# Delta-rule queries and keys kept channel-major and unscaled, with lengths and beta as biases and row factors

## The chip, the cores and the metric

The kernel runs on one core of a Trainium2 chip. The metric is the device time of one launch in microseconds. A profiled execution gives the trace from which all rows of this document come.

## The reference, cut to what matters

One inference step of a two-layer encoder for two request groups, 2048 prompt positions and 64 sample positions, all in fp32. Layer 0 is latent attention beside a matrix memory. Layer 1, which the change touches, is a gated delta rule with eight heads of 128 channels:

```python
def l2norm(x):
    return x * lax.rsqrt(jnp.sum(x * x, axis=-1, keepdims=True) + EPS)
...
    q, k, v = split_cols(jax.nn.silu(conv), (G_HEADS * G_DK, G_HEADS * G_DK, G_HEADS * G_DV))
    q = l2norm(split_heads(q, G_HEADS, G_DK)) * (G_DK ** -0.5)
    k = l2norm(split_heads(k, G_HEADS, G_DK))
...
    decay = jnp.exp(jnp.where(incl, G[..., :, None] - G[..., None, :], -jnp.inf))
    A = beta[..., :, None] * jnp.einsum('bhlk,bhsk->bhls', k, k) * decay * strict
    rhs = jnp.concatenate([beta[..., None] * v, (beta * jnp.exp(G))[..., None] * k], axis=-1)
    sol = lax.linalg.triangular_solve(A + jnp.eye(L, dtype=jnp.float32), rhs,
                                      left_side=True, lower=True, unit_diagonal=True)
```

The projection of the layer is h @ w_in (1024 to 3072 channels of q, k and v, 16 of decay and beta, 1024 of z), followed by a causal convolution of width 4 and a SiLU.

## The kernel before

The program is a chain of phases, each with its own blocks of instructions for the five engines: setup, project_a, project_past, attend, mlstm (layer 0), then project_c, local and recur (layer 1). The change touches setup, these last three and build, which lays out what stays in SBUF.

**project_c** (L1487 to L1843) makes the projection channel-major: a block is one head's 128 channels for one round of positions. There are five rounds, the sample tile (64 positions) and four of 512 prompt positions, and 24 blocks in each (8 q, 8 k, 8 v heads). A block is eight fp32 products on PE into a PSUM bank (L1693, 16 records), ACT's copy into xb (L1747), POOL's copies of the three columns before it and after it (L1658, L1661), the four taps on DVE (L1810, L1812), ACT's tanh (L1751) and DVE's SiLU (L1820) into sl. The turn of a block makes it token-major: four transposes on PE (L1708) into tok, and for q and k the squares with accumulation on ACT (L1765), the mean on DVE (L1826), a power on POOL (L1666), and the scaled copy on DVE into ts (L1831); for v a plain copy by ACT (L1774). SP stores ts to the scratch tensor qkv (L1628). Items of other kinds (norm, x, z, ab) make the normalised input and the z and decay columns.

All engines walk one list of items, each doing its own part of an item before it goes on. The list is written by put_block:

```python
            while len(late) > (2 if r <= 1 else 1):
                work.append(late.pop(0))
```

So in the second to fourth prompt round the order is block b+1, turn b, block b+2, turn b+1. In the first prompt round the blocks of the sample tile are woven in, and a turn stands two blocks behind its own block.

**local** (L1848 to L2429) does what needs no state, per tile of 128 positions (two chunks): SP loads q and k token-major (qk, 1 MB, L1970); POOL scales k by the root of beta (kp, L2280; the root is one power over all tiles, L2264), PE transposes both (L2086), ACT evacuates them (L2192), SP stores them as g_kT and g_qT for the recurrence (L1976, L1978). PE forms the decays from POOL's masked gm (L2284, L2093), ACT their Exp into M (L2200); PE the products of keys with keys and with queries (L2079), DVE the negated, decayed matrix nA (L2333) and the masked scores aT (L2343, with POOL's mu, L2292). nA is stored (L1983) and its 32x32 diagonal blocks are gathered from there, a head to a partition (L1994), inverted in batches of four tiles by DVE (L2351 to L2366), sent back (L2023 loads the inverse's blocks), and nA itself is loaded again for the two upper levels of the inverse on PE (L2105 to L2139), which trail by LAG = 9 tiles. PE, ACT, DVE and POOL each have an order written out by hand; SP's one queue has gather, next_levels, store_turned, load, store_levels and store_products in a fixed order per tile.

**recur** (L2432 to L2798) walks the 17 tiles one after the other: SP loads kT, qT, TT, aT, k and v, z and x two buffers deep (L2535), PE makes the products with the state (L2594) and the output projection (L2612), POOL scales k and v (L2696, L2699), DVE and ACT do the rest.

## Time and profile before

| what | us |
|---|---|
| median of three runs (lowest, highest) | 4374.23 (4369.23, 4382.79) |
| the profiled execution | 4370.64 |
| its span | 4368.7 |
| PE busy in the span | 3961.8 (91%) |
| DVE, ACT, POOL busy | 1761.5, 1090.5, 570.2 |
| project_c, from 2430 to 3522 | 1092 |
| local, from 3522 to 3919 | 397 |
| recur, from 3919 to the end | 450 |

The span is the time from the first to the last instruction in the trace, the profiled execution's time lies around it. Busy times are sums over an engine's instructions. The bounds of the phases are read from the first and the last instruction of their lines. PEclk is the share of full speed that was granted to PE: 1.00 is 2.4 GHz, 0.50 is 1.2 GHz.

### The profile page before, as it was taken

How to read it: one execution, taken by the hardware profiler on the slowest of the kernel's cores; microseconds unless marked ns; L12 is line 12 of the kernel's file. 1: busy time of each engine (PE TensorE's matmuls, PEld its weight loads, DVE VectorE, ACT ScalarE, POOL GpSimd, SP SyncE). 2: the span in 40 equal slices, each digit the busy share in tenths (PEclk: the TensorE clock that was granted, in tenths of full speed). 3: DMA queues.
4: the chain of work that ended last, by engine and by line, in shares of the span. 5: the costliest groups of instructions: out<-in, count | busy, mean ns of one | idle time of the engine just before them, and what ended most of it. 6: DMA issues, size and time to landing. Idle time of an engine off the chain costs nothing. (4 is left out here: it accounts for less than half of the span.)

```text
span 4368.7 us, 48058 instructions
## 1 busy us (share of the span) xinstructions
PE 3961.8 (91%) x17721; PEld 2284.6 (52%) x17721; DVE 1761.5 (40%) x3171; ACT 1090.5 (25%) x2867; POOL 570.2 (13%) x689
## 2 busy tenths in 40 slices
PE   6999999997889999989999599999999958757998
PEld 2555555553355555555555355545454447655665
DVE  0222222222245555434443254344444437534564
ACT  1111111110134444311111222332332223311222
POOL 0000000000000000000000111111111166304542
PEclk9999999998779999978888699999999978858999
DMA  7211111115431000032211511111111147846552
GB/s 269 72 51 51 51 51 48 48 44 180 123 88 32 18 23 13 11 118 62 77 58 51 187 32 35 47 46 44 46 41 34 36 165 246 259 144 259 203 196 101
DMA packets 278887, 399.30 MB, mean 91 GB/s; under 512 B 79095, under 2 KB 188610, under 8 KB 274346
## 3 DMA queue, kind: packets, MB, share of 16 engines
q1 hardware_dynamic: 240198, 344.55, 23.9%
q0 software_dynamic: 7536, 26.09, 2.0%
q10 hardware_dynamic: 30964, 26.13, 1.9%
q8 instruction: 120, 1.97, 0.2%
q14 instruction: 69, 0.57, 0.0%
HBM read 246.98 MB, written 149.72 MB: 91 GB/s over the span
## 5 line engine op out<-in xcount | busy, mean ns | idle before, releaser
L382 PE MATMUL a_bank<-a_w_in,a_hT 128*128 128x512 f32 (+5 forms) x2176 | 779.7, 514 | 5.6 <-ACT a_qT L521 3.4
L1693 PE MATMUL d_bank<-d_hT,d_w_in 128*128 128x512 f32 (+1 forms) x1920 | 731.8, 536 | 6.3 <-ACT d_hT L1736 6.3
L382 PEld LDWEIGHTS a_bank<-a_w_in,a_hT 128*128 128x128 f32 (+1 forms) x2176 | 383.5, 187 | 374.8 <-issue 319.6
L1693 PEld LDWEIGHTS d_bank<-d_hT,d_w_in 128*128 128x128 f32 x1920 | 339.6, 196 | 347.9 <-issue 347.9
L876 PE MATMUL c_ps<-c_kT,c_q 96*128 96x512 f32 (+5 forms) x688 | 306.7, 581 | 21.2 <-DMA c_kT<-scratch_kT 10.0
L1699 PE MATMUL d_bank<-d_w_in,d_hT 128*128 128x512 f32 (+3 forms) x816 | 277.6, 491 | 0.0
L1232 PE MATMUL m_bank<-m_w_out,m_mixT 128*128 128x512 f32 (+1 forms) x544 | 269.0, 652 | 1.3 <-ACT m_mixT L1340 1.3
L1812 DVE SCALAR_TENSOR_TENSOR d_cv<-d_xb,k_wconv,d_cv 128x512 f32<-128x512 f32 (+1 forms) x360 | 237.0, 658 | 12.8
L2612 PE MATMUL r_bank<-r_w_out,r_mixT 128*128 128x512 f32 (+1 forms) x544 | 236.3, 592 | 2.1 <-ACT r_mixT L2651 2.1
L1007 DVE TENSOR_REDUCE c_part<-c_ps 128x1 f32<-128x1024 f32 (+9 forms) x144 | 137.7, 960 | 185.9 <-PE c_ps L876 183.6
L975 ACT ACTIVATE c_prob<-c_ps,c_negmax 128x1024 f32<-128x1024 f32 (+8 forms) x208 | 176.9, 852 | 134.8 <-DVE c_negmax L1011 86.5
L889 PE MATMUL c_pst<-k_consts,c_prob 128*128 128x128 f32 (+1 forms) x1160 | 200.2, 290 | 9.7 <-DVE c_probT L952 6.0
L876 PEld LDWEIGHTS c_ps<-c_kT,c_q 96*128 96x128 f32 (+1 forms) x688 | 125.5, 200 | 154.7 <-issue 133.6
L911 PE MATMUL c_pso<-c_probT,c_v 128*64 128x128 f32 (+1 forms) x2320 | 205.9, 294 | 0.2 <-DVE c_probT L952 0.2
L1699 PEld LDWEIGHTS d_bank<-d_w_in,d_hT 128*128 128x128 f32 (+1 forms) x816 | 136.4, 199 | 116.8 <-issue 116.4
L1232 PEld LDWEIGHTS m_bank<-m_w_out,m_mixT 128*128 128x128 f32 (+1 forms) x544 | 110.3, 209 | 139.2 <-issue 138.2
L889 PEld LDWEIGHTS c_pst<-k_consts,c_prob 128*128 128x128 f32 (+1 forms) x1160 | 135.1, 147 | 83.1 <-issue 52.1
L1810 DVE TENSOR_SCALAR d_cv<-d_xb,k_wconv 128x512 f32<-128x512 f32 (+1 forms) x120 | 52.8, 440 | 308.5 <-ACT d_xb L1747 297.2
L959 ACT ACTIVATE c_probT<-c_pst 128x512 f32<-128x512 f32 (+3 forms) x172 | 94.1, 547 | 322.8 <-PE c_pst L889 322.6
L2612 PEld LDWEIGHTS r_bank<-r_w_out,r_mixT 128*128 128x128 f32 (+1 forms) x544 | 100.4, 187 | 125.8 <-issue 123.6
L1751 ACT ACTIVATE d_th<-d_cv 128x512 f32<-128x512 f32 (+1 forms) x120 | 66.6, 555 | 372.4 <-DVE d_cv L1812 372.4
L911 PEld LDWEIGHTS c_pso<-c_probT,c_v 128*64 128x64 f32 x2320 | 123.5, 142 | 57.1 <-issue 50.9
(344 smaller groups left out, 4889.6 us busy)
## 6 DMA issues: line engine op xcount, KB each, us to landing
scratch_qkv<-d_ts SPq DMA_DIRECT2D x96, 256.0 KB, 2.2
l_qk<-scratch_qkv SPq DMA_DIRECT2D x17, 1024.0 KB, 7.4
r_kv<-scratch_qkv SPq DMA_DIRECT2D x17, 1024.0 KB, 5.7
p_wada<-in_a_w_ada SPq DMA_DIRECT2D x3, 4096.0 KB, 27.0
b_wada<-in_c_w_ada ACTq DMA_DIRECT2D x3, 4096.0 KB, 24.1
d_w_in<-in_c_w_in SPq DMA_DIRECT2D x6, 2048.0 KB, 13.4
scratch_g_kT<-l_kT SPq DMA_DIRECT2D x17, 512.0 KB, 3.2
scratch_g_qT<-l_qT SPq DMA_DIRECT2D x17, 512.0 KB, 4.3
```

The lines of the kernel that those rows point to most:

```text
L382: mm = nc.tensor.matmul(o[:n, 0:w], hT[u][:, k, :n], w_in[:, k, c0:c0 + w], start=(k == 0), stop=(k == KD - 1))
L876: mm = nc.tensor.matmul(ps[:n, o:o + b - a], q[k % 2][:, h, :n], kT[:, h, col0[t] + a:col0[t] + b], start=True, stop=True)
L889: mm = nc.tensor.transpose(pst[c % 2][:w, j % 4, :n], prob[s % 2][:n, j * P:j * P + w], ident[:n, :n])
L911: mm = nc.tensor.matmul(pso[k % 2][u * DV:(u + 1) * DV, h0 // 2, :n], v[:w, col0[t] // P + j, (h0 + u) * DV:(h0 + u + 1) * DV], probT[(2 * ...
L959: return nc.scalar.activation(out, src, ACT.Copy)
L975: nc.scalar.activation(prob[s % 2][:n, c0:c1], ps[:n, o:o + c1 - c0], ACT.Exp, bias=negmax[:n, s % 2:s % 2 + 1], accum_out=sums[at(t) % 2] ...
L1007: nc.vector.tensor_reduce(part[:n, s % 2, i:i + 1], ps[:n, o:o + c1 - c0], AXX, ALU.max).then_inc(part_max, 1)
L1232: mm = nc.tensor.matmul(o[:n, :], mixT[:, k, :n], w_out[:, k, half * 512:(half + 1) * 512], start=(k == 0), stop=(k == KD - 1))
L1693: mm = nc.tensor.matmul(o[:, 0:w.w], w_in[:, k, w.a * P:(w.a + 1) * P], hT[w.r % 2][:, k, 0:w.w], start=(k == 0), stop=(k == KD - 1))
L1699: mm = nc.tensor.matmul(o[:n, 0:width], hT[w.r % 2][:, k, w.a * P:w.a * P + n], w_in[:, k, c0:c0 + width], start=(k == 0), stop=(k == KD - 1))
L1812: ins = nc.vector.scalar_tensor_tensor(cv[:, 0:w.w], xb[u][:, j:j + w.w], tap[j], cv[:, 0:w.w], ALU.mult, ALU.add)
L2612: mm = nc.tensor.matmul(o[:n, :], mixT[:, k, :n], w_out[:, k, half * 512:(half + 1) * 512], start=(k == 0), stop=(k == KD - 1))
```

## The change

Queries and keys leave the projection as they come out of the SiLU, channel-major and without being scaled: SP stores sl itself as g_qT and g_kT. Queries are no longer transposed. Keys and values still are, unscaled, for the recurrence. The sums of squares come from PE: POOL squares sl, PE multiplies each 128 columns of the squares with eight columns of ones, and DVE copies the sums to a small table, ss. The turn's place in the list of items is the same.

In the local stage the reciprocal lengths and beta enter as a bias of the Exp that makes M, one instruction per head, and as factors (nk, bk, eq) that the recurrence takes for its scaling of v, k and its variance. The stage loads g_kT and g_qT; the scaling of k, the transposes, their evacuations, their stores and the power are gone. nA stays in SBUF, eleven tiles deep, and only its diagonal blocks are stored (g_D, four stores per tile with runs of 32 numbers), to be gathered with one load. The scores are copied out of PSUM by ACT and masked by POOL, where DVE did both. aT and the inverse (TT) are stored and loaded in two parts, without the quarter that is zero; the recurrence clears that quarter once. The zero padding of the sample tile moves into setup. The diff, cut to its core:

```diff
+            sp.wait_ge(zero_set, 1)
+            for name in ("g_kT", "g_qT"):
+                sp.dma_start(sc[name][TS][:, :, DEC:P], zero[:, :, :]).then_inc(pad_stored, 16)
+            for j in range(2, 6):
+                sp.dma_start(sc["qkv"][SEQ + DEC:SEQ + P, j * 512:(j + 1) * 512].rearrange("p (h d) -> p h d", d=64),
+                             zero[0:64, :, :]).then_inc(pad_stored, 16)
+            sp.wait_ge(pad_stored, 16 * 6)
...
-                u = w.k % 2
                 t0 = ROUNDS[w.r][0]
-                sp.wait_ge(turned_out[u], w.k // 2 + 1)
-                dst = sc["qkv"][t0 * P:t0 * P + w.w, w.a * P:(w.a + 1) * P]
-                sp.dma_start(dst.rearrange("(j p) c -> p j c", p=w.n), ts[u][:w.n, 0:w.tiles, :]).then_inc(st_t[u], 16)
+                if w.a < 2 * GH:
+                    u = w.k % 2
+                    sp.wait_ge(silu_done, w.k + 1)
+                    dst = sc["g_qT" if w.a < GH else "g_kT"][t0:t0 + w.tiles, :, w.a % GH, 0:w.n]
+                    sp.dma_start(dst.rearrange("j c n -> c j n"),
+                                 sl[u][:, 0:w.w].rearrange("c (j n) -> c j n", n=w.n)).then_inc(st_s[u], 16)
+                if w.a >= GH:
+                    u = w.v % 2
+                    sp.wait_ge(turned_out[u], w.v // 2 + 1)
+                    dst = sc["qkv"][t0 * P:t0 * P + w.w, w.a * P:(w.a + 1) * P]
+                    sp.dma_start(dst.rearrange("(j p) c -> p j c", p=w.n), ts[u][:w.n, 0:w.tiles, :]).then_inc(st_t[u], 16)
...
-                    m = w.tiles
-                    pool.wait_ge(q_mean, w.q + 1)
-                    nc.gpsimd.tensor_tensor(ss[:w.n, 8:8 + m], ss[:w.n, 4:4 + m], K["expo"][:w.n, 0:m],
-                                            ALU.pow).then_inc(q_rstd, 1)
+                    pool.wait_ge(silu_done, w.k + 1)
+                    if w.q >= 1:
+                        pool.wait_ge(summed, w.q)
+                    nc.gpsimd.tensor_tensor(sq[:, 0:w.w], sl[w.k % 2][:, 0:w.w], sl[w.k % 2][:, 0:w.w], ALU.mult).then_inc(squared, 1)
...
+                    if w.a >= GH:
+                        u = w.v % 2
+                        pe.wait_ge(silu_done, w.k + 1)
+                        if w.v >= 2:
+                            pe.wait_ge(turned_out[u], w.v // 2)
+                        for j in range(w.tiles):
+                            mm = nc.tensor.transpose(tok[u][:n, j, :], sl[w.k % 2][:, j * n:(j + 1) * n], ident)
+                        mm.then_inc(turned[u], 1)
+                    if w.a < 2 * GH:
+                        pe.wait_ge(squared, w.q + 1)
+                        if w.q >= 1:
+                            pe.wait_ge(sums_out, w.q)
+                        else:
+                            pe.wait_ge(past_set, 1)
+                        if tails:
+                            pe.wait_ge(tail_out, tails)
+                        c0 = 256 + w.q % 2 * 32
+                        for j in range(w.tiles):
+                            mm = nc.tensor.matmul(psc[:n, c0 + 8 * j:c0 + 8 * j + 8], sq[:, j * n:(j + 1) * n], ones[:, 0:8],
+                                                  start=True, stop=True)
+                        mm.then_inc(summed, 1)
...
-                elif w.kind == "turn":
-                    u = w.k % 2
-                    act.wait_ge(turned[u], w.k // 2 + 1)
-                    if w.a < 2 * GH:
-                        if w.q >= 1:
-                            act.wait_ge(q_mean, w.q)
-                        for j in range(w.tiles):
-                            ins = nc.scalar.activation(junk[:n, 0:P], tok[u][:n, j, :], ACT.Square,
-                                                       accum_out=ss[:n, j:j + 1])
-                            if j < w.tiles - 1:
-                                ch.link(ins)
-                        ins.then_inc(squared, 1)
-                        act.wait_ge(squared, w.q + 1)
-                    else:
-                        if w.k >= 2:
-                            act.wait_ge(st_t[u], 16 * (w.k // 2))
-                        nc.scalar.activation(ts[u][:n, 0:w.tiles, :], tok[u][:n, 0:w.tiles, :], ACT.Copy).then_inc(turned_out[u], 1)
+                elif w.kind == "turn" and w.a >= GH:
+                    u = w.v % 2
+                    act.wait_ge(turned[u], w.v // 2 + 1)
+                    if w.v >= 2:
+                        act.wait_ge(st_t[u], 16 * (w.v // 2))
+                    nc.scalar.activation(ts[u][:n, 0:w.tiles, :], tok[u][:n, 0:w.tiles, :], ACT.Copy).then_inc(turned_out[u], 1)
...
-                    u, m = w.k % 2, w.tiles
-                    dve.wait_ge(squared, w.q + 1)
-
-                    nc.vector.tensor_scalar(ss[:n, 4:4 + m], ss[:n, 0:m], EPS, float(GD) if w.a < GH else 1.0,
-                                            ALU.add, ALU.mult).then_inc(q_mean, 1)
-                    dve.wait_ge(q_rstd, w.q + 1)
-                    if w.k >= 2:
-                        dve.wait_ge(st_t[u], 16 * (w.k // 2))
-                    nc.vector.tensor_tensor(ts[u][:n, 0:m, :], tok[u][:n, 0:m, :],
-                                            ss[:n, 8:8 + m].unsqueeze(2).broadcast_to([n, m, P]),
-                                            ALU.mult).then_inc(turned_out[u], 1)
+                    t0, m, c0 = ROUNDS[w.r][0], w.tiles, 256 + w.q % 2 * 32
+                    dve.wait_ge(summed, w.q + 1)
+                    nc.vector.tensor_copy(K["ss"][:n, t0:t0 + m, w.a],
+                                          psc[:n, c0:c0 + 8 * m].rearrange("p (j e) -> p j e", e=8)[:, :, 0]).then_inc(sums_out, 1)
...
-            work += [("E", a), ("KT", a + 1), ("QT", a + 1), ("KK0", a), ("KK1", a), ("qk", a)]
+            work += [("E", a), ("KK0", a), ("KK1", a), ("qk", a)]
         for i in range(TILES - LAG):
             a = i + LAG
-            more = a + 1 < TILES
-            work += [("X32", i), ("E", a), ("TT32", i)] + [("KT", a + 1)] * more + [("X64", i)] + [("QT", a + 1)] * more + \
-                    [("KK0", a), ("TT64", i), ("KK1", a), ("qk", a)]
+            work += [("X32", i), ("E", a), ("TT32", i), ("KK0", a), ("X64", i), ("KK1", a), ("TT64", i), ("qk", a)]
...
+                sp.dma_start(kT[u][:, :, :], sc["g_kT"][t]).then_inc(kT_in[u], 16)
+                sp.dma_start(qT[u][:, :, :], sc["g_qT"][t]).then_inc(qT_in[u], 16)
...
-                sp.dma_start(sc["g_nA"][TL[i]], nA[u][:, :, :]).then_inc(st_nA[u], 16)
-                used(sp, "qk1", i)
-                sp.dma_start(sc["g_aT"][TL[i]], aT[u][:, :, :]).then_inc(st_aT[u], 16)
+                for r in range(NB):
+                    sp.dma_start(sc["g_D"][t][r * GH:(r + 1) * GH, :].rearrange("h (s i) -> s h i", i=SQ),
+                                 nA[i % DEEP][quarter(r), :, quarter(r)]).then_inc(st_D[u], 16)
+                sp.wait_ge(aT_ready, 2 * i + 2)
+                sp.dma_start(sc["g_aT"][t][0:64], aT[u][0:64, :, :]).then_inc(st_aT[u], 16)
+                sp.dma_start(sc["g_aT"][t][64:128, :, 64:128], aT[u][64:128, :, 64:128]).then_inc(st_aT[u], 16)
...
-                sp.wait_ge(st_nA[i % 2], 16 * (i // 2 + 1))
-                for r in range(NB):
-                    m = j * 32 + r * 8
-                    sp.dma_start(B[b % 2][m:m + 8, 0:SQ * SQ].rearrange("p (s i) -> p s i", i=SQ),
-                                 sc["g_nA"][TL[i], quarter(r), :, quarter(r)].rearrange("s h i -> h s i")).then_inc(B_in[b % 2], 16)
+                sp.wait_ge(st_D[i % 2], 64 * (i // 2 + 1))
+                sp.dma_start(B[b % 2][j * 32:(j + 1) * 32, 0:SQ * SQ], sc["g_D"][TL[i]]).then_inc(B_in[b % 2], 16)
...
-                sp.dma_start(nAr[v][:, :, :], sc["g_nA"][TL[i]]).then_inc(lv_in[v], 16)
...
-                    nc.scalar.activation(M[i % 2][:, heads(c), :], view(o), ACT.Exp).then_inc(free, 1)
+                    for h in range(4):
+                        ins = nc.scalar.activation(M[i % 2][:, 4 * c + h, :], o[:, h * P:(h + 1) * P], ACT.Exp,
+                                                   bias=lb[:, TL[i], 4 * c + h:4 * c + h + 1])
...
+            def scores(i):
+                for c in GR:
+                    o, free = take(act, f"qk{c}", i)
+                    if i >= 1:
+                        act.wait_ge(aT_ready, 2 * (i - 1) + c + 1)
+                    nc.scalar.activation(qs[:, heads(c), :], view(o), ACT.Copy).then_inc(free, 1)
...
-            nc.gpsimd.tensor_tensor(root[:, :, :].rearrange("p t h -> p (t h)"), bt[:, :, :].rearrange("p t h -> p (t h)"),
-                                    half[:, :], ALU.pow).then_inc(root_ready, 1)
...
-                nc.gpsimd.tensor_tensor(kp[u][:, :, :], qk[u][:, 1], over_rows(root[:, t, :]), ALU.mult).then_inc(kp_ready, 1)
...
+            def scores(i):
+                u = i % 2
+                for c in GR:
+                    used(pool, f"qk{c}", i)
+                    pool.wait_ge(mu_ready, 2 * i + c + 1)
+                    if c == 0 and i >= 2:
+                        pool.wait_ge(st_aT[u], 32 * (i // 2))
+                    nc.gpsimd.tensor_tensor(aT[u][:, heads(c), :], qs[:, heads(c), :], mu[:, heads(c), :],
+                                            ALU.mult).then_inc(aT_ready, 1)
...
-            def attended(i):
-                u = i % 2
-                for c in GR:
-                    o, free = take(dve, f"qk{c}", i)
-                    dve.wait_ge(mu_ready, 2 * i + c + 1)
-                    if c == 0 and i >= 2:
-                        dve.wait_ge(st_aT[u], 16 * (i // 2))
-                    nc.vector.tensor_tensor(aT[u][:, heads(c), :], view(o), mu[:, heads(c), :], ALU.mult).then_inc(free, 1)
...
+                for src, dst, got in (("g_TT", TT, TT_in), ("g_aT", aT, aT_in)):
+                    sp.dma_start(dst[u][0:64, :, :], sc[src][t][0:64]).then_inc(got[u], 16)
+                    sp.dma_start(dst[u][64:128, :, 64:128], sc[src][t][64:128, :, 64:128]).then_inc(got[u], 16)
...
-                nc.vector.tensor_scalar(ms[:, GH:2 * GH], ms[:, 0:GH], 1.0 / GD, EPS, ALU.mult, ALU.add).then_inc(o_mean, 1)
+                nc.vector.scalar_tensor_tensor(ms[:, GH:2 * GH], ms[:, 0:GH], 1.0 / GD, K["eq"][:, t, :],
+                                               ALU.mult, ALU.add).then_inc(o_mean, 1)
```

The parts not shown rename semaphores, declare and place tensors in SBUF, and change the small parameter work of local (the logarithm of the lengths on ACT, nk and bk as Exp) and of recur (wk from bk, vb from nk).

## Rows read from the trace of the kernel before

**Rows 1.** Windows: stretch, us, busy PE PEld DVE ACT POOL, PEclk, DMA, GB/s.

```profile
2830.00:3522.00 692.00, 686.95 (x1998) 333.63 (x1997) 310.24 (x513) 204.82 (x638) 83.35 (x200) 1.00 0.13 41
3554.00:3809.00 255.00, 201.95 (x1914) 173.03 (x1912) 174.77 (x200) 85.74 (x162) 143.88 (x92) 0.86 0.80 257
3809.00:3919.00 110.00, 61.59 (x976) 60.15 (x976) 38.87 (x53) 24.72 (x47) 0.00 (x0) 0.50 0.44 134
```

**Rows 2.** Timeline of one block and the turn of the block before it.

```profile
3102.53 7.03 PE L1693 MATMUL d_bank<-d_hT,d_w_in 128*128 128x512 f32 x16
...
3109.40 0.60 PE L1708 MATMUL d_tok<-k_consts,d_sl 128*128 128x128 f32 x4
...
3109.60 0.60 ACT L1747 ACTIVATE d_xb<-d_bank 128x512 f32<-128x512 f32 x1 [5.87 <-PE d_bank L1693]
...
3109.83 4.46 PE L1693 MATMUL d_bank<-d_hT,d_w_in 128*128 128x512 f32 x10
3110.26 0.19 POOL L1661 COPY d_past<-d_xb 128x3 f32<-128x3 f32 x1 [8.46 <-ACT d_xb L1747]
3110.33 0.49 DVE L1810 TENSOR_SCALAR d_cv<-d_xb,k_wconv 128x512 f32<-128x512 f32 x1 [5.42 <-ACT d_xb L1747]
...
3110.85 2.33 DVE L1812 SCALAR_TENSOR_TENSOR d_cv<-d_xb,k_wconv,d_cv 128x512 f32<-128x512 f32 x3
...
3113.88 0.69 DVE L1820 SCALAR_TENSOR_TENSOR d_sl<-d_th,d_cv 128x512 f32<-128x512 f32 x1 [0.70 <-ACT d_th L1751]
```

**Rows 3.** Waits between 2430 and 3522 us: us in total, times, longest.

```profile
PE d_tok L1708 <- DVE d_sl L1820: 2.9, 1, 2.9
```

**Rows 4.** Single lines of POOL: ns min/median/max, first and last start.

```profile
L2292 POOL TENSOR_TENSOR l_mu<-l_M,k_consts x34: 1262/1272/4797, 3564.7 to 3798.8; 128x512 f32<-128x512 f32 x34
...
L2709 POOL TENSOR_TENSOR r_Sd<-r_S,k_sx x34: 1031/1036/2024, 3933.5 to 4311.4; 128x512 f32<-128x512 f32 x34
```

**Rows 5.** Timeline of the recurrence, POOL beside DVE.

```profile
4111.92 1.91 POOL L2696 TENSOR_TENSOR r_ke<-r_kv,r_wk 128x1024 f32<-128x1024 f32 x1
...
4112.44 2.47 DVE L2749 SCALAR_TENSOR_TENSOR r_yo<-r_x,r_fs,r_g_fin 128x1024 f32<-128x1024 f32 x1
...
4113.78 2.88 POOL L2699 TENSOR_TENSOR r_vb<-r_kv,k_root 128x1024 f32<-128x1024 f32 x1
```

**Rows 6.** Timeline of the local stage, products of eight columns.

```profile
3567.46 0.73 PE L2096 MATMUL l_bank<-k_gg,k_consts 128*128 128x8 f32 x6
```

**Rows 7.** Windows of 3 us in the local stage.

```profile
3592.00:3595.00 3.00, 1.36 (x11) 1.03 (x11) 2.93 (x6) 1.24 (x3) 1.14 (x2) 1.00 0.50 206
3604.00:3607.00 3.00, 0.48 (x4) 0.44 (x4) 2.93 (x5) 0.09 (x1) 2.42 (x2) 0.98 0.35 145
3607.00:3610.00 3.00, 3.00 (x15) 2.82 (x14) 3.00 (x4) 1.79 (x3) 2.19 (x2) 0.50 0.71 283
```

**Rows 8.** Timeline, PE after a wait in the local stage.

```profile
3606.52 0.83 PE L2086 MATMUL l_bank<-k_consts,l_kp 128*128 128x128 f32 x4 [3.06 <-DVE l_nA L2333]
```

**Rows 9.** Local stage: timeline, a wait, landings of L2023, a DVE line.

```profile
3529.43 22.10 POOL L2264 TENSOR_TENSOR k_root<-l_bt,l_half 128x136 f32<-128x136 f32 x1 [4.27 <-DVE k_gg L2315]
...
3563.32 0.69 DVE L2333 SCALAR_TENSOR_TENSOR l_nA<-l_bank,l_M 128x512 f32<-128x512 f32 x1 [30.84 <-PE l_bank L2079]
...
3581.31 1.29 DVE L2333 SCALAR_TENSOR_TENSOR l_nA<-l_bank,l_M 128x512 f32<-128x512 f32 x2
...
3669.01 1.28 DVE L2333 SCALAR_TENSOR_TENSOR l_nA<-l_bank,l_M 128x512 f32<-128x512 f32 x2
...
3809.18 1.29 DVE L2333 SCALAR_TENSOR_TENSOR l_nA<-l_bank,l_M 128x512 f32<-128x512 f32 x2
...
DVE l_prod L2351 <- DMA l_B<-scratch_g_nA: 35.7, 4, 15.4
...
DMA to landing us min/median/max: 1.8/2.1/3.3
...
L2343 DVE TENSOR_TENSOR l_aT<-l_bank,l_mu 128x512 f32<-128x512 f32 x34 | 21.9, 681 | 2.2 <-POOL l_mu L2292 1.8 <-PE l_bank L2079 0.4
```

More of the change, by code:

```diff
@@ L2299, in _ @@
                 nc.gpsimd.memset(Tc[v][:, :, :], 0.0).then_inc(cleared, 1)
+            pool.wait_ge(par_d, 3)
+            sources(0)
             for a in range(TILES):
+                if a + 1 < TILES:
+                    sources(a + 1)
                 masks(a)
-                if a + 2 < TILES:
-                    keys(a + 2)
+                scores(a)
         @block.vector
@@ L2847, in build, with keep, run @@
-        for phase in (local, recur):
-            with nc.cleanup_on_exit():
-                phase(nc, io, sc, K)
+        T1 = NT + 1
+        def keep(stack, shapes):
+            for name, shape in shapes.items():
+                K[name] = stack.enter_context(nc.sbuf_tensor("k_" + name, shape, F32))
+        def run(*phases):
+            for phase in phases:
+                with nc.cleanup_on_exit():
+                    phase(nc, io, sc, K)
+        keep(ctx, {"consts": [P, len(CONST_NAMES), P], "cols": [P, 83], "wconv": [P, 96], "silu_c": [P, 16],
+                   "shift": [P, 2, KD, 2], "scale": [P, 2, KD, 2], "g_gout": [P, GD], "a_log": [P, GH], "dt_b": [P, GH],
+                   "abb": [P, T1, 16], "ss": [P, T1, 16], "expo": [P, 16]})
@@ L2853, in shape_tables @@
+        run(local, recur)
 def shape_tables():
```

273 lines of the change are left out of this document (117 added, 156 removed).

## The prediction

> **What bounds the kernel now.** I read the table of stretches first, then the timeline of one block, the waits, and single instructions for prices. The change touches the last three phases. In the projection of layer 1 PE is the bound: of 692 us it is busy 687 at clock 1.00, DVE 310, ACT 205, POOL 83, DMA at 0.13 [rows 1]. The local stage has three regimes: a start in which nothing can run before a POOL instruction of 22 us has made the square roots [rows 9], tiles with DVE and POOL busy in 175 and 144 of 255 us at a DMA share of 0.80, and a tail of 110 us at clock 0.50 [rows 1].
>
> [Rows 2] show one block of the projection. PE ends block b+1 at 3109.40 (call it X), does four transposes for the turn of block b until X+0.43, and starts the next block at 3109.83. It hardly ever waits at a turn: one wait of 2.9 us in the whole phase [rows 3]. The reason is in the order: turn b stands behind block b+1 in the list that all engines walk, and what PE needs for it (the SiLU of b) came from DVE 5.2 us after block b's end, inside the 7.03 us of block b+1. Everything else about a turn (squares, sums, roots, scaling) ran on ACT, DVE and POOL, after PE and beside it.
>
> **Projection, the squares.** The change moves the sum of squares of queries and keys onto PE (four products with a ones matrix of eight columns), and these need POOL's 128x512 square of b first. POOL walks the same list: the square of b stands behind its tail copy of block b+1, which waits for ACT's copy of b+1 out of PSUM, which waits for PE to end b+1. So PE must stop at every wide turn until this chain has run. From [rows 2]: ACT copies from X+0.20 to X+0.80, POOL's tail copy ends at X+1.05, the square could start at X+1.15. DVE starts its tap L1810 at X+0.93 and holds until X+1.42. [Rows 5] show what POOL and DVE do to each other: POOL takes 1.91 us for a 128x1024 product and 2.88 for the next of the same shape that starts while a DVE instruction runs; each waits for the other's whole instruction. So I take the start at X+1.42. No row has POOL squaring 128x512 from one tile; the two nearest are 1.27 us (L2292, two full operands) and 1.03 (L2709, one broadcast) [rows 4]. I take 1.27, as both operands are full: end at X+2.69. Then 0.1 for the semaphore (in rows 2 POOL follows ACT's end by 0.06, DVE by 0.13), and the sums: four fp32 products are eight records, and six records of the same shape took 0.73 us [rows 6], so 0.97. The next block starts at X+3.76 and not at X+0.43: 3.3 us per wide turn. Keys still have their transposes, queries not; both lie inside the wait. There are 64 such turns (16 heads of q and k in each of four rounds): 64 x 3.3 = 211 us. From below: square of 1.03 not held by DVE, 2.8 x 64 = 179. From above: the square loses to the first L1812 as well (0.8 us more), 4.1 x 64 = 262. The 16 narrow turns (64 columns) of the sample tile share the pattern; three lie in the phase's start; the rest have short copies and squares: 13 x 1.1 = 14 (0 to 21).
>
> **Projection, the rest.** ACT loses the squares with accumulation, DVE a mean and a scaling of 128x512, POOL the small powers; DVE gains a copy of four sums. None of this was on PE's path, so it is worth nothing. The queue of SP gets 128 wide stores in place of 96 (keys are stored twice, in two layouts); at a DMA share of 0.13 and with two blocks until a buffer is needed again, nothing.
>
> **The clock.** A PE that stops may come back slower. [Rows 7]: in one stretch of 3 us PE was busy 1.36 and stayed at 1.00; in another it was busy 0.48, behind a wait of 3.06 us [rows 8], and the next 3 us ran at 0.50 (1.2 GHz). At half speed from 3606.52 or from 3607 to 3610 a fall costs 1.74 or 1.5 us; I take 1.65. The new stop, 2.3 to 2.8 us with light work around it, lies between the two. I take a fall in half of the 64 cycles: 53 us (0 to 106). The Trainium skill ("TensorE: Matmul & The Clock Gate", What's actually happening) says that the half rate is the default and that an idle array goes back to it; by that alone the sum would have the whole 106, while the first of rows 7 shows a gap that cost nothing.
>
> **Local stage.** Removed: the load of q and k token by token, keys scaled on POOL, 16 transposes and four evacuations per tile, two stores of 512 KB, the store and the reload of the full negated product (only its diagonal blocks go out), the power. Added: keys and queries loaded turned (2 x 512 KB), eight Exp of 128x128 with a bias for two of 128x512, ACT's copy of the scores and POOL's product with the mask in place of DVE's. ACT, 86 of 255 us busy [rows 1], covers its part (four copies of 0.60 us less, two more, and about 1 us for the Exp). By stages: the start loses the power's 22.1 us and 3 of scaling and transposing ahead of the first DVE product at 3563.32 [rows 9]: -25. From tile 0 to tile 1 (3563.32 to 3581.31) transposes went through the chain: -4. Tiles 1 to 8 run at (3669.01-3581.31)/7 = 12.5 us with DVE as the bound; DVE's L2343, 21.9 us over 34, is 1.28 per tile: 7 x 1.28 = -9. Tiles 8 to 16 run at (3809.18-3669.01)/8 = 17.5 us [rows 9]: there SP's queue stands behind landings (DVE waited 35.7 us in four waits for the gathered blocks). With far fewer bytes I take 14 us, about halfway to DVE's pace of 11.2: -28 (0 to -48). The tail is PE at half clock with its loads: -4. Sum -70 (-30 to -100). SP has a new wait, for POOL's product, in front of the store of aT; the loads of the tile after next and the next gather stand behind it, a tile's time ahead of need. The stores of diagonal blocks write runs of 128 bytes. Reading such runs takes 2.1 us to land [rows 9]; I add nothing. The Trainium skill ("DMA: Bandwidth & Descriptors", Specifications) says that transfers under 512 B are done as read-modify-write below line rate; no run here shows its price for a store, and if it doubled a landing the estimate would be 2.1 us at each of five batches, inside the bounds.
>
> **Setup and recurrence.** The six padding stores stand in the setup behind its weight loads, and the phase ends with PE's work on these weights, which covers them. Without that cover they would cost a landing, 2 to 3 us by the nearest row [rows 9]. The recurrence does the same products on PE; two of its loads are split in two and move a quarter less, each fetched a tile ahead: nothing, within 2 us either way, the price of one landing.
>
> **Sum.** 211 + 14 + 53 - 70 = +208 us on the profiled execution's 4370.64 us (span 4368.7), which lies 3.6 below the median 4374.23: forecast 4582 us.
>
> **Rivals.**
> - R1, the clock falls at every stop: 53 more, 4635. For it: the stop is nearer to 3.06 than to 1.6 us. Against: the transposes and sums break it up. 0.20.
> - R2, the square goes behind the first L1812: 64 x 0.8 = 51 more, 4633. DVE issues its next tap 0.03 us after the last [rows 2]; but in rows 5 the waiting engine did get in. 0.12.
> - R3, the local stage doesn't shorten, since POOL becomes its bound: masks and sources, now with the scores, are 6 products of 1.27 us per tile, 7.6 alone and near 12 when each waits for DVE. Only the start is won: 40 less gain, 4622. 0.10.
> - R4, the other side: PE finds the square done. Silu b ends 5.2 us after its block, so 2.3 us before X (0.43 and 7.03 less 5.2 [rows 2]), enough for 1.27, so if POOL came to the square ahead of block b+1's tail copy the price would be the sums alone: for queries 0.97-0.43, for keys 0.97, 64 x 0.75 = 48. With -70: 4374.2-22 = 4352. It decides on which of the two POOL reaches first; the list puts the tail copy first. 0.07.
>
> **How the numbers follow.** The forecast has 0.50, a result near zero 0.01. About 0.3% (13 us) is what a measurement of this kernel can tell from no change. Only R4 is faster: 0.07; same 0.01; slower 0.92. Low end: 179 + 0 + 0 - 100 is +79, with 3.6 above the profiled one 4457, so 4458. High end: R1 with R2 would be 4686, and a local stage that gains only 50 makes 4706. R4 and sums beyond both ends leave 2 in 10 out.
>
> **What would show it.** Right: in the waits of the projection PE waits for POOL's square some 64 times, 2.2 to 2.8 us each; blocks follow each other at 10.3 to 10.8 us instead of 7.5; PE's busy time is near 0.75 with a clock below 1.00; the projection lasts 1290 to 1370 us (1092 now); POOL's square starts 1.1 to 1.5 us after PE's block end. The first product of the local stage comes about 25 us sooner, and the stage lasts 325 us, not 396. Wrong: no wait of PE at turns (R4), clock 1.00 throughout (then 53 less), or tiles of the local stage with POOL busy all the time (R3).

## The result, and the profile after

The changed kernel takes 4644.92 us (median of 4 runs, 4639.32 to 4648.59) against 4374.89 (4 runs, 4369.23 to 4382.79): 1.0615 times as long, with an interval from 1.0595 to 1.0635. The profiled execution took 4646.06 us, its span is 4644.4, 275.7 longer than the span before. By stages, from the first and last instruction of their lines:

| stretch | before | after | difference | forecast |
|---|---|---|---|---|
| start to the first block product of the projection | 2443.7 | 2436.7 | -7.0 | 0 |
| first to last block product (L1693, now L1722) | 1069.2 | 1381.9 | +312.7 | +278 |
| to DVE's first product of the local stage | 50.4 | 25.1 | -25.3 | -25 |
| DVE's first to its last product there | 246.5 | 237.3 | -9.2 | -41 |
| to the end (tail of the local stage, recurrence) | 558.9 | 563.4 | +4.5 | -4 |

The first line is made of phases that the change leaves alone, but for six stores: in the profiles of all kernels of this study it lies between 2436.7 and 2450.7, and the kernel before lies inside that, at 2443.7. So it says how far two traces differ there for no reason that was found.

As in the prediction, a wide turn is one of 512 positions and a narrow turn one of the sample tile's 64. The next rows are one block of the projection in the changed kernel where the clock is full, from its timeline (ACT's copy is L1791 now, POOL's tail copy L1689, the square L1695, DVE's taps L1843 and L1845, the sums L1750).

```profile
3568.47 0.60 ACT L1791 ACTIVATE d_xb<-d_bank 128x512 f32<-128x512 f32 x1 [6.27 <-PE d_bank L1722]
3569.12 0.19 POOL L1689 COPY d_past<-d_xb 128x3 f32<-128x3 f32 x1 [16.75 <-ACT d_xb L1791]
3569.20 0.49 DVE L1843 TENSOR_SCALAR d_cv<-d_xb,k_wconv 128x512 f32<-128x512 f32 x1 [5.82 <-ACT d_xb L1791]
3569.39 1.19 POOL L1695 TENSOR_TENSOR d_sq<-d_sl 128x512 f32<-128x512 f32 x1
3569.72 2.98 DVE L1845 SCALAR_TENSOR_TENSOR d_cv<-d_xb,k_wconv,d_cv 128x512 f32<-128x512 f32 x3
...
3570.63 1.06 PE L1750 MATMUL d_psc<-k_consts,d_sq 128*128 128x8 f32 x8 [2.20 <-POOL d_sq L1695]
...
3571.55 7.11 PE L1722 MATMUL d_bank<-d_hT,d_w_in 128*128 128x512 f32 x16
...
3580.86 1.06 PE L1750 MATMUL d_psc<-k_consts,d_sq 128*128 128x8 f32 x8 [2.20 <-POOL d_sq L1695]
```

They answer to [rows 2]. With X set 0.20 ahead of ACT's copy, as it lies there, X is 3568.27. The square starts at X+1.12, just behind POOL's tail copy, the sums at X+2.36, the next block at X+3.28: PE stood still for 2.2 us, as the list says it must. From sums to sums a turn takes 3580.86-3570.63 = 10.23 us. Before, it took 3109.83-3102.53 = 7.30 from block to block [rows 2], since the transposes begin while the block's last product still runs. A wide turn costs 2.93 us more. Where the clock falls, the timeline reads:

```profile
3300.24 1.86 PE L1750 MATMUL d_psc<-k_consts,d_sq 128*128 128x8 f32 x8 [2.21 <-POOL d_sq L1695]
...
3301.95 9.68 PE L1722 MATMUL d_bank<-d_hT,d_w_in 128*128 128x512 f32 x16
...
3313.83 1.79 PE L1750 MATMUL d_psc<-k_consts,d_sq 128*128 128x8 f32 x8 [2.21 <-POOL d_sq L1695]
```

The sums and about half of the block run at half speed, 1.86 and 9.68 us instead of 1.06 and 7.11, and the turn takes 3313.83-3300.24 = 13.59: a fall costs 3.36 us more. How much of the time, the windows tell (columns as in [rows 1]). The kernel before, in three stretches that end at the first transposes of a round's first tile, and the same stretches of the changed kernel, with the local stage's tiles 1 to 8, 8 to 16 and its tail behind:

```profile
2481.00:2854.00 373.00, 365.19 (x1253) 196.01 (x1254) 167.06 (x359) 107.93 (x369) 52.85 (x147) 0.96 0.13 39
2854.00:3095.00 241.00, 241.00 (x707) 117.38 (x706) 108.59 (x181) 75.65 (x233) 30.32 (x72) 1.00 0.14 44
3095.00:3513.00 418.00, 418.00 (x1204) 201.95 (x1203) 186.98 (x308) 118.95 (x374) 47.77 (x117) 1.00 0.12 39
```

```profile
2481.00:2997.00 516.00, 453.91 (x1390) 244.53 (x1391) 163.28 (x326) 82.00 (x195) 63.70 (x146) 0.83 0.10 33
2997.00:3315.00 318.00, 286.18 (x800) 142.69 (x801) 107.14 (x165) 57.28 (x112) 38.97 (x72) 0.90 0.12 40
3315.00:3818.00 503.00, 450.42 (x1377) 224.32 (x1378) 181.06 (x277) 88.21 (x165) 62.52 (x114) 0.99 0.12 39
...
3864.40:3944.80 80.40, 54.62 (x318) 45.91 (x318) 68.51 (x62) 24.10 (x69) 65.79 (x37) 0.81 0.58 155
3944.80:4081.00 136.20, 116.76 (x1184) 100.14 (x1185) 79.10 (x94) 49.51 (x129) 60.43 (x46) 0.72 0.59 144
4081.00:4196.00 115.00, 63.91 (x1016) 62.23 (x1014) 36.95 (x50) 25.59 (x49) 6.05 (x9) 0.51 0.37 87
```

The stretches hold 21, 16 and 27 wide turns and grew by 143, 77 and 85 us. At 2.93 a turn, 62, 47 and 79 of that are the stops with their sums. In the last stretch there is hardly anything else and the clock is 0.99. In the second it is 0.90, and in the first, which has the sample tile's blocks woven in, 0.83. By the granted clock in the trace, it falls 24 times in the first stretch (twice in the kernel before) and 14 times in the other two, with their 43 wide turns (in the kernel before not once). In the first stretch the narrow turns wait too; groups of PE by form, and the first two and the fourth narrow turn in the timeline:

```profile
L1750 PE MATMUL d_psc<-k_consts,d_sq 128*128 128x8 f32 x512 | 77.0, 277 | 127.2 <-POOL d_sq L1695 127.2
...
L1750 PE MATMUL d_psc<-k_consts,d_sq 128*64 128x8 f32 x32 | 6.0, 261 | 30.0 <-POOL d_sq L1695 30.0
...
2465.05 0.38 PE L1750 MATMUL d_psc<-k_consts,d_sq 128*64 128x8 f32 x2 [6.43 <-POOL d_sq L1695]
...
2481.01 0.38 PE L1750 MATMUL d_psc<-k_consts,d_sq 128*64 128x8 f32 x2 [10.38 <-POOL d_sq L1695]
...
2501.02 0.38 PE L1750 MATMUL d_psc<-k_consts,d_sq 128*64 128x8 f32 x2 [1.02 <-POOL d_sq L1695]
```

The 64 wide turns waited 127.2 us for the square, 1.8 to 2.2 each, where [rows 3] had 2.9 in one wait. Of the 30.0 us of the 16 narrow ones, 16.8 are the first two, in the start of the phase; the other 14 waited 13.2 us, 0.9 each.

### The profile page after: what moved, and what is told of

Same layout as the page of the kernel before. It is cut to its first block and busy times, and to the rows that moved or that the text cites. A ratio compares the mean times of both kernels' runs of the same rounds, so it can differ in the third digit from the quotient of the medians.

```text
span 4644.4 us, 47688 instructions
## 1 busy us (share of the span) xinstructions
PE 4120.8 (89%) x17857; PEld 2372.2 (51%) x17857; DVE 1728.9 (37%) x3060; ACT 1013.4 (22%) x2433; POOL 593.4 (13%) x709
## 5 line engine op out<-in xcount | busy, mean ns | idle before, releaser
L1722 PE MATMUL d_bank<-d_hT,d_w_in 128*128 128x512 f32 (+1 forms) x1920 | 786.3, 568 | 4.5 <-ACT d_hT L1780 4.5
L1722 PEld LDWEIGHTS d_bank<-d_hT,d_w_in 128*128 128x128 f32 x1920 | 364.0, 210 | 372.2 <-issue 372.0
L1728 PE MATMUL d_bank<-d_w_in,d_hT 128*128 128x512 f32 (+3 forms) x816 | 316.6, 543 | 0.0
L1845 DVE SCALAR_TENSOR_TENSOR d_cv<-d_xb,k_wconv,d_cv 128x512 f32<-128x512 f32 (+1 forms) x360 | 279.1, 775 | 12.9
L1843 DVE TENSOR_SCALAR d_cv<-d_xb,k_wconv 128x512 f32<-128x512 f32 (+1 forms) x120 | 52.9, 441 | 562.6 <-ACT d_xb L1791 554.3
L1750 PE MATMUL d_psc<-k_consts,d_sq 128*128 128x8 f32 (+1 forms) x544 | 83.0, 276 | 157.3 <-POOL d_sq L1695 157.3
L1728 PEld LDWEIGHTS d_bank<-d_w_in,d_hT 128*128 128x128 f32 (+1 forms) x816 | 150.3, 217 | 140.2 <-issue 140.1
L1791 ACT ACTIVATE d_xb<-d_bank 128x512 f32<-128x512 f32 (+1 forms) x120 | 62.6, 522 | 549.1 <-PE d_bank L1722 536.6
L1750 PEld LDWEIGHTS d_psc<-k_consts,d_sq 128*128 128x128 f32 (+1 forms) x544 | 75.6, 214 | 195.8 <-POOL d_sq L1695 195.8
## 6 DMA issues: line engine op xcount, KB each, us to landing
d_w_in<-in_c_w_in SPq DMA_DIRECT2D x6, 2048.0 KB, 13.1
```

Source lines behind the costliest of these rows:

```text
L1722: mm = nc.tensor.matmul(o[:, 0:w.w], w_in[:, k, w.a * P:(w.a + 1) * P], hT[w.r % 2][:, k, 0:w.w], start=(k == 0), stop=(k == KD - 1))
L1728: mm = nc.tensor.matmul(o[:n, 0:width], hT[w.r % 2][:, k, w.a * P:w.a * P + n], w_in[:, k, c0:c0 + width], start=(k == 0), stop=(k == KD - 1))
L1750: mm = nc.tensor.matmul(psc[:n, c0 + 8 * j:c0 + 8 * j + 8], sq[:, j * n:(j + 1) * n], ones[:, 0:8], start=True, stop=True)
L1845: ins = nc.vector.scalar_tensor_tensor(cv[:, 0:w.w], xb[u][:, j:j + w.w], tap[j], cv[:, 0:w.w], ALU.mult, ALU.add)
```

## The experiments

Times are medians; the kernel before lay at 4372 to 4376 beside them.

**e1, the square ahead of the tail copy.**

```diff
                     nc.gpsimd.tensor_copy(xb[u][:, 0:3], ends).then_inc(headed, 1)
+                    if w in early:
+                        square(early[w])
...
-                elif w.kind == "turn" and w.a < 2 * GH:
+                elif w.kind == "turn" and w in wide and w not in early.values():
+                    square(w)
```

> Edit: on POOL, the square of block b stands ahead of the tail copy of block b+1 (rival R4's order), everything else as in the changed kernel. Theory (the place of the square in POOL's list makes PE's stop, and the stop makes the clock fall): PE's 64 stops of 2.2 us vanish, the clock of the projection goes back to 1.00, a block follows the last in 7.03+0.97 us for queries and 7.03+0.97+0.43 for keys; the projection loses about 260 us, total 4385 us (4370 to 4410). Rival (thin products of eight columns are by themselves too little work to hold the clock): stops vanish but falls remain, 64 x 2.2 = 141 less, about 4505. Rival (POOL's square is no cheaper there, since DVE holds it up or it starts too late): stops of over 0.5 us remain, over 4550.

4449.77 us, 1.0174 [1.015, 1.0198] of before: 195 less than the changed kernel, 65 above what I expected. Its timeline in the third round, two turns of the first round, and what the sums (L1760) waited for in total, their weight loads counted with them:

```profile
3306.04 1.04 POOL L1676 TENSOR_TENSOR d_sq<-d_sl 128x512 f32<-128x512 f32 x1 [3.79 <-DVE d_sl L1868]
...
3316.68 0.60 PE L1748 MATMUL d_tok<-k_consts,d_sl 128*128 128x128 f32 x4
...
3317.11 0.96 PE L1760 MATMUL d_psc<-k_consts,d_sq 128*128 128x8 f32 x8
...
3317.93 7.11 PE L1732 MATMUL d_bank<-d_hT,d_w_in 128*128 128x512 f32 x16
...
2517.14 0.30 PE L1760 MATMUL d_psc<-k_consts,d_sq 128*64 128x8 f32 x2 [2.66 <-DVE k_ss L1873]
...
2538.34 0.35 PE L1760 MATMUL d_psc<-k_consts,d_sq 128*64 128x8 f32 x2 [2.66 <-DVE k_ss L1873]
...
  POOL d_sq L1676: 38.0, 8
  DVE k_ss L1873: 32.2, 13
```

In the later rounds the theory holds: POOL has the square ready ahead of need (10 us in the rows shown, 2.3 in the turn before them), and the sums follow the transposes without a stop. Of the 64 wide turns two still wait, 1.05 us each; with the first two narrow ones (6.1 and 10.4 us) they make up the waits for POOL, 18.6 us of PE's products. The second and third stretch are 13.7 and 20.5 us longer than before over 43 turns, 0.80 each (R4's price was 0.75). The order of POOL's list made the stop. The first stretch, with the first round, stayed 73 us longer than before, which makes most of the 65 us. There a second wait came up behind the first: 13 times PE waits for DVE to copy the previous sums out of the bank, 2.66 us in the rows shown, because in that round a narrow block of 2 us stands between two turns and DVE's copy stands behind a whole block of DVE's own work.

**e1b, DVE's copy of the sums ahead of the SiLU**, on top of e1.

```diff
                     ins.then_inc(convolved, 1)
+                    if w in early:
+                        sums(early[w])
                     dve.wait_ge(tanhed, w.k + 1)
```

> Edit: e1_square_early, and DVE copies the sums of block b out of PSUM between the taps and the SiLU of block b+1, not after the SiLU. In e1 PE waits 13 times 2.0 to 2.7 us (31 us) for that copy in the first prompt round, where narrow turns follow wide ones closely, and the clock there is 0.87. Theory (a second wait of the same kind, for DVE's copy, stood behind the wait for the square; the last turn's sums have to leave the bank first): the waits fall below 0.8 us, the clock there rises, 30 to 45 us less than e1 (4450), about 4412. Rival (the first round is slow for the narrow products themselves): under 10 us less than e1.

4411.42 us, 38 less than e1, as expected. Of the waits for that copy this is left:

```profile
  DVE k_ss L1838: 14.1, 13
```

That is 1.1 us each on the mean, so not below the 0.8 expected; the mean clock of the first stretch rose from 0.91 in e1 to 0.94.

**e2, the stop filled with work.**

```diff
+                        if w.tiles == 4 and w.a < 2 * GH:
+                            for j in range(14):
+                                nc.tensor.transpose(tok[u][:, j % 4, :], w_in[:, 0, 0:P], ident)
...
+                    if w.a < GH and w.tiles == 4:
+                        pe.wait_ge(turned_out[0], sum(1 for y in tokens if y.v % 2 == 0 and y.k < w.k))
+                        for j in range(18):
+                            nc.tensor.transpose(tok[0][:, j % 4, :], w_in[:, 0, 0:P], ident)
```

> Edit: the changed kernel, and in each of the 64 wide turns PE makes 18 (queries) or 14 (keys) transposes of a constant into a bank that is free then, ahead of its wait for the square; nothing reads them. The stop stays as long as it was, but PE works through it (18 x 0.109 = 2.0 us). Theory (of the 313 us that the projection grew, 64 x 2.77 = 177 are the stop and about 120 are blocks run at half clock after it): the clock stays near 1.00, 100 to 130 us less, about 4530. Rival (the falls come from elsewhere, or the cycles are long for another reason): no gain, 4640 to 4660, blocks of 9.7 us remain.

4561.54 us, 83 less than the changed kernel, under the 100 to 130 expected. One filled stop, and the three stretches:

```profile
3307.55 1.69 PE L1739 MATMUL d_tok<-k_consts,d_w_in 128*128 128x128 f32 x14
...
3309.92 1.06 PE L1757 MATMUL d_psc<-k_consts,d_sq 128*128 128x8 f32 x8 [0.24 <-POOL d_sq L1695]
...
2482.00:2950.00 468.00, 441.63 (x1733) 254.44 (x1733) 162.48 (x325) 81.73 (x195) 64.69 (x147) 0.93 0.12 36
2950.00:3238.00 288.00, 284.06 (x1061) 156.65 (x1060) 107.32 (x166) 57.32 (x112) 39.11 (x73) 1.00 0.14 44
3238.00:3735.00 497.00, 490.40 (x1800) 268.21 (x1801) 181.58 (x277) 88.17 (x165) 62.55 (x114) 1.00 0.13 40
```

PE now waits 0.24 us for the square, the sums run at full speed, and the clock is 1.00 in the second and third stretch, 0.93 in the first, where the narrow turns were not filled. The stretches are 95, 47 and 79 us longer than before, against 143, 77 and 85. In the last two that is the wide turns alone, 16 and 27 x 2.93 = 47 and 79. (The 2.77 and 177 of the expectation take a turn before as 7.46 us.) So e2 gave back 48+30+6 = 84 us of half clock. Some is left in its first stretch: 0.07 of 468 us, 33, against 0.04 of 373, 15, in the kernel before. That is 18 more, an estimate that takes PE as busy throughout. So the half clock cost about 102 us, the wide turns 64 x 2.93 = 188, and 95-62-18 = 15 in the first stretch, with 7 between the first block product and its start at 2481, are left for the narrow turns. That makes 312 of the 312.7.

**e3, the scores back on DVE.** In the local stage, DVE's product from PSUM (the removed function attended) takes the place of ACT's copy, POOL's product and SP's wait for it:

```diff
                 solve(a)
                 decayed(a)
+                attended(a)
```

> Edit: the changed kernel with the masked scores made as before the change, by DVE straight from PSUM, without ACT's copy, POOL's product and SP's wait for POOL. Theory (the local stage's tiles 8 to 16 did not get shorter because scores go through ACT and POOL, with masks and sources queued behind): tiles 8 to 16 fall from 135 to about 115 us, tiles 1 to 8 grow by 7 x 1.28 = 9, total 10 to 15 us less. Rival (PE at half clock sets tiles 8 to 16): no gain there, total 0 to 10 us more.

4656.69 us, 12 more than the changed kernel; its tiles 8 to 16 took 136.5 us (135.6 in the changed kernel), tiles 1 to 8 89.1 (80.3). The path of the scores was not what held the late tiles: the theory, which had them at 115, falls. How far such a figure can be trusted, the profiles of e1, e1b, e2, e5 and e6 show, whose local stage is the changed kernel's: their tiles 8 to 16 took from 129.2 (e1b) to 139.3 us (e6). In the early ones the difference is near 9 us, so moving 1.28 us a tile from DVE to POOL was worth what was forecast, 7 x 1.28 = 9.

**e4, the transposes put back as work for PE.**

```diff
+                    turns("KK0", i, kT[u])
                     products("KK0", i, kT[u], kT[u])
                 elif name == "KK1":
+                    turns("KK1", i, kT[u])
```

> Edit: the changed kernel, with 16 transposes of the keys per tile of the local stage put back on PE ahead of the products of keys, into the same banks, overwritten by the products; nothing reads them (that is PE's share of the removed work, without loads, scaling, evacuations and stores). Theory (without these transposes PE is idle longer between its steps and falls to half clock: 0.72 in tiles 8 to 16, 0.85 before): clock back to 0.80 or more, total the same within 5 us or up to 15 less, though PE has 17 x 1.75 = 30 us more to do. Rival (PE is bound by the amount of its work there): 15 to 30 us more. Rival (PE does not matter there): same within 5 us at a clock unchanged.

4678.21 us, but in a range from 4652 to 4687: the projection, which is the same program there, took 1410 us in its profile, not 1382, so it met more falls (1378 to 1382 us in e3, e7 and e8, which share that program too). The stage itself, first to last product of DVE, took 234.3 us, not 237.3, and its late tiles 132.5 in this window:

```profile
3980.00:4114.00 134.00, 114.48 (x1350) 99.40 (x1350) 81.54 (x95) 51.45 (x131) 65.93 (x49) 0.87 0.61 148
```

The clock went from 0.72 to 0.87 and the tiles stayed within what the same program shows. So the removed transposes had kept PE at speed. That PE's speed doesn't matter for these tiles is not shown: the edit also gave PE 16 transposes a tile ahead of the products that DVE waits for, and the higher clock may have paid for them.

**e7, six stores per tile issued by ACT.**

```diff
-                if a < TILES:
-                    store_products(a)
...
+                    act.dma_start(sc["g_D"][TL[i]][r * GH:(r + 1) * GH, :].rearrange("h (s i) -> s h i", i=SQ),
+                                  nA[i % DEEP][quarter(r), :, quarter(r)]).then_inc(st_D[i % 2], 16)
+                if i >= 1:
+                    store_scores(i - 1)
```

> Edit: the changed kernel; in the local stage ACT issues the four stores of diagonal blocks (after its copies of the scores) and, one tile later, the two stores of the masked scores; SP's queue loses six of its issues per tile and its wait for POOL. Theory (tiles 8 to 16 are set by SP's queue: issues of 0.45 to 0.8 us each, behind waits for POOL and for PE's last product): tiles 8 to 16 fall from 136 to 115 us or less, total 20 us less than the changed kernel. Rival (the chain of PE, ACT and DVE from X32 to TT64 sets them): within 6 us. Rival (ACT, which stops at its issues, delays that chain): 10 us more.

4654.33 us, 9 more than the changed kernel, tiles 8 to 16 143 us. Relieving SP's queue didn't help. But DVE's wait for PE's product grew to 60.9 us (41.6 in the changed kernel), so what ACT lost by its issues may hide a gain; by itself e7 doesn't exclude the queue.

**e8, DVE's step of the inverse ahead of its copy.** What was left is a loop between DVE and PE. Waits of the changed kernel in tiles 8 to 16 (us in total, times, longest):

```profile
DVE l_TTo L2389 <- PE l_bank L2115: 41.6, 8, 8.7
...
DVE l_prod L2332 <- DMA l_B<-scratch_g_D: 13.1, 2, 6.6
```

```diff
             for a in range(TILES):
+                solve(a)
                 if a >= LAG:
                     level32_out(a - LAG)
-                solve(a)
                 decayed(a)
```

> Edit: the changed kernel; in the local stage DVE makes its step of the inverse of the gathered blocks (solve) ahead of its copy of the tile nine back (L2389), not after it. In tiles 8 to 16 of the changed kernel DVE waits 41.6 us in 8 waits (one per tile, up to 8.7) for PE's product of that copy, then does its step of 7 us, and PE meets DVE's next product late. Theory (this loop, PE's first products of a tile and DVE's step one behind the other, sets tiles 8 to 16): these waits fall below 10 us in total, tiles 8 to 16 from 136 to 100 to 115 us, total 20 to 35 us less than the changed kernel. Rival (PE's own work at half clock and the chain through ACT set them): DVE waits elsewhere, total within 8 us of it.

4638.52 us (4628.53 to 4652.92), only 6 less, which by the total alone is the rival's result. Its trace shows the stage: DVE's product of tiles 8 and 16, the window between them, and waits there.

```profile
3955.46 1.28 DVE L2323 SCALAR_TENSOR_TENSOR l_nA<-l_bank,l_M 128x512 f32<-128x512 f32 x2
...
4066.72 1.29 DVE L2323 SCALAR_TENSOR_TENSOR l_nA<-l_bank,l_M 128x512 f32<-128x512 f32 x2
...
3955.40:4066.70 111.30, 91.68 (x1158) 79.67 (x1158) 80.69 (x93) 48.13 (x127) 67.39 (x46) 0.86 0.71 175
...
DVE l_prod L2332 <- DMA l_B<-scratch_g_D: 23.6, 2, 13.1
...
PE l_bank L2139 <- DVE l_TTo L2389: 15.7, 5, 8.1
```

Tiles 8 to 16 take 4066.72-3955.46 = 111.3 us, 24.4 less and far below the 129 to 139 of the unchanged order, and DVE's wait for that product is no longer among the first waits. e9 repeats it, with 111.9. So the loop was the bound. PE's clock is 0.86, about what e4 reached without that gain. PE now waits for DVE's later copy (15.7), and DVE for the gathered blocks (23.6 in two waits). In this profile the untouched phases ended 14 us later than in the changed kernel's (2450.7 against 2436.7), which hides half of the gain in the profile; why they vary stays open.

**e5, e6 and e9, versions against the kernel before.** e5 is e1b with the squares of keys summed by ACT from PSUM, as before the change; e6 makes the queries' squares and the ones bf16; e9 is e6 with e8's order.

```diff
-        wide = [w for w in turns if w.a < 2 * GH]
+        wide = [w for w in turns if w.a < GH]
...
+                            ch.link(nc.scalar.activation(junk[:n, 0:P], tok[u][:n, j, :], ACT.Square,
+                                                         accum_out=K["ss"][:n, t0 + j, w.a:w.a + 1]))
...
-        sq = sb("sq", [P, W])
+        sq, ones_b = (ctx.enter_context(nc.sbuf_tensor("d_" + n, [P, m], mybir.dt.bfloat16)) for n, m in (("sq", W), ("ones_b", 8)))
```

> Edit: e1b_copy_early, and the squares of keys are summed by ACT with accumulation from the transposed keys in PSUM, as before the change; only queries go through POOL's square and PE's sums. Theory (with no stop left, the sums' price on PE is 0.97 us per turn, less 0.43 for the transposes that queries lose): 32 x 0.54 = 17 us and some 10 in the first round over the projection of the kernel before, with the local stage's -35 and the recurrence's +3 a total of 4350 to 4375, so about 4365, the same as before or just faster. Rival (ACT's squares make it late for the blocks): waits of PE for ACT or for banks, over 4385.

> Edit: e5_keys_on_act with the queries' squares and the ones in bf16 (POOL rounds its product), so that a sum is one record and not two. Theory (a sum's price on PE is by its records): four records of 0.12 in place of eight, 40 x 0.45 = 15 to 20 us less than e5, about 4348, faster than the kernel before by some 0.5%. Rival (the price is by something else, the wait for the square or the weight load): within 5 us of e5.

> Edit: e6_bf16_squares and e8_solve_first together. If e8's theory holds: 20 to 35 us less than e6 (4341), 4306 to 4321, 1.2 to 1.6% faster than the kernel before. If its rival holds: within 8 us of e6.

e5 took 4365.93 us, 0.9979 [0.9965, 0.9993] of before; e6 4341.03, 0.9914 [0.9897, 0.993], 25 less than e5 where 15 to 20 were expected; e9 4327.70, 0.989 [0.9874, 0.9907], 13 less than e6 and so short of the 20 to 35 expected. From the first to the last block product, e5 took 1100.0 us, e6 and e9 1079.7: 31 and 10.5 more than the kernel before. In e6 the sums of a turn are four records:

```profile
2880.77 0.24 PE L1761 MATMUL d_psc<-d_ones_b,d_sq 128*128 128x8 bf16 x4
2880.87 7.11 PE L1733 MATMUL d_bank<-d_hT,d_w_in 128*128 128x512 f32 x16
```

A turn of a query costs PE 0.1 us now (2880.87 behind 2880.77) where its transposes cost 0.43. The local stage of e9, first to last product, took 212.2 us, of e6 240.2.

## Why the prediction was right, and where its terms were off

**The direction and the mechanism** were right: the square stands behind the tail copy, PE stops at each of the 64 wide turns, and e1, which changes that order alone, takes the stops out. 4644.92 lies inside the range, 63 above the forecast (67 by the profiles); of the rivals, R1's and R2's numbers are nearer, but neither mechanism is what happened. That the miss is no larger is in part luck, since errors went both ways: the wide turns came out 23 us under the forecast, the clock 49 over, the narrow turns 8 over, the local stage with all behind it 40 over, and the phases ahead 7 under by chance. (The low end has a slip: 79 above the median is 4453, not 4457.) Of the signs, the square's place (X+1.12) came as said; PE's waits (1.8 to 2.2 us) and the turn (10.23) lie at or just under their lower ends, the projection (1403 us by its first and last instruction) and the local stage (some 365) above their forecasts, and PE was busy in 0.90 of the last two stretches, not 0.75.

**The stop**: 2.93 us a turn, 188 in all, not 3.3 and 211. The step that failed is "So I take the start at X+1.42": POOL's square began at X+1.12, 0.19 us into DVE's tap L1843. It took 1.19 us, and 1.04 in e1 where DVE stood still, so the taps held it by no more than 0.15. It was DVE's first L1845 that waited, 1.41 us instead of 0.75, or 2.98 for three where [rows 2] have 2.33. So R2's order is the reverse of the one seen. Of the 0.48 us by which the next block came sooner than X+3.76, the start made 0.30. The lower bound, 2.8, was nearest, though its square of 1.03 was too short. The Trainium skill ("SBUF — State Buffer", Who interferes with whom) says that a DVE instruction with two inputs in SBUF contends with a POOL instruction that reads SBUF, and that the order of issue decides which of the two waits. The two-input tap that waited 0.66 us behind the square agrees.

**The clock**: about 102 us, not 53. The step is "At half speed ... a fall costs 1.74 or 1.5 us; I take 1.65". In the last two stretches 14 falls cost 30+6 = 36 us, 2.6 each, and 3.36 in the turn shown. The price I took came from one fall in the local stage that was over within some 3 us; behind the projection's stop the half speed can last through the sums and half of a block. The number of falls, half of the 64 cycles, was near by chance: 14 in the 43 turns of the last two stretches, 24 in the first, where narrow turns stand between 21 wide ones. R1 (every cycle falls) was wrong: in the third stretch the same stop left the clock at 0.99. Why it fell in one stretch and not in the next stays open. The Trainium skill's rule ("TensorE: Matmul & The Clock Gate", What's actually happening), that an idle array goes back to the half rate, holds in e2's sense, that a busy stop kept the clock up at 1.00, but as a forecast of a fall at each stop it says too much here: 14 falls for 43 stops.

**The narrow turns**: 22 us by what is left over, not 14. The 13 that were priced waited 11.8 us, 0.9 each, near the 1.1 forecast, and their sums came to some 0.3 each. The step is "three lie in the phase's start", which was put at nothing: the first two waited 6.43 and 10.38 us, and the time from the first block product to 2481, ahead of the first stretch, grew by 7. e1 and e1b showed the next wait of the same kind behind the square, DVE's copy of the sums, which the prediction did not name.

**The local stage**: the start was right, 25 us. From tile 0 to 1 the chain did not shorten, 20.8 us (18.0 before). DVE's products, in the timeline after, answer to [rows 9]:

```profile
3843.66 0.69 DVE L2323 SCALAR_TENSOR_TENSOR l_nA<-l_bank,l_M 128x512 f32<-128x512 f32 x1 [5.29 <-PE l_bank L2085]
...
3864.45 0.69 DVE L2323 SCALAR_TENSOR_TENSOR l_nA<-l_bank,l_M 128x512 f32<-128x512 f32 x1
...
3944.79 1.28 DVE L2323 SCALAR_TENSOR_TENSOR l_nA<-l_bank,l_M 128x512 f32<-128x512 f32 x2
...
4080.42 1.29 DVE L2323 SCALAR_TENSOR_TENSOR l_nA<-l_bank,l_M 128x512 f32<-128x512 f32 x2
```

Tiles 1 to 8 take (3944.79-3864.45)/7 = 11.5 us, near the forecast (12.5 less 1.28). Tiles 8 to 16 take 17.0, not 14. The step that failed is "there SP's queue stands behind landings": the DMA share fell from 0.80 to 0.59, and the tiles stayed. They are set by a loop, PE's first products, DVE's copy of one, DVE's step of the inverse, DVE's product, PE again, which the change left as it was. e8 shows it, by breaking the loop and leaving the queue alone; e3 excludes the scores, while e4 and e7 each took something away with what they gave. The kernel before had both waits in these tiles:

```profile
DVE l_TTo L2408 <- PE l_bank L2115: 24.7, 8, 8.4
DVE l_prod L2351 <- DMA l_B<-scratch_g_nA: 21.0, 2, 15.4
```

In the changed kernel the second fell to 13.1 us and the first rose to 41.6: what the gathered blocks gave, the loop took. (Over the whole stage the waits for the gathered blocks did not shrink: 36.0 us in four, 35.7 before.) Which of the two set the tiles before the change was not tested. R3 had nearly the right sum (only the start is won) for a wrong reason: POOL is busy in 60 of 136 us there.

**The rest**: the setup shows no cost within the 14 us by which the untouched phases vary. The stores with runs of 128 bytes landed in 1.6 us (median), so nothing had to be added for them. Tail and recurrence took 4.5 us more, where I had 4 less. By the first and last instructions of the phases it lies in the recurrence, 449.6 us and 444.9 before, outside the 2 us that I gave it; what makes that up was not tested.

## What to carry to other kernels

When work is moved between engines that all walk one list, look for what stands ahead of it in the list of the engine that gets it: a small instruction behind another item's wait stops the bound engine by the whole chain. Taking one wait out brings up the next (here the copy that frees the bank), so price both. Before a queue is named as the bound of a stage, show the loop that closes there; fewer bytes move nothing if an engine's own order is the loop.

## What the runs showed of the hardware that I had not expected

Stops of 1.8 to 2.2 us went with a fall of the clock in some stretches (0.83, 0.90) and hardly in another (0.99), and the same program took from 1378 to 1410 us in its projection in five profiles. POOL's square of one tile takes 1.04 us alone and 1.19 beside DVE's taps, and the two-input tap that meets it 1.41 instead of 0.75. Sums of eight columns take PE 0.96 us in eight fp32 records and 0.24 in four bf16 ones.
